# A hybrid decoder layer: q, k and v projected with tokens on the partitions, x transposed before its norm

### What does this kernel compute?

```
h = rmsnorm(x, g_mix);  q(8x64) | k(2x64) | v(2x64) | xr(512) | yr(512) = h @ w_in
q, k = rope16(rmsnorm(q, g_q)), rope16(rmsnorm(k, g_k))     # first 16 of 64 dimensions turned
attn = softmax([q k^T / 8 in a window of 128, sink]) v      # without the sink's column
xc   = conv4(xr) + b
r, i = sigmoid(xc @ w_a + b_a), sigmoid(xc @ w_x + b_x)     # 8 diagonal blocks of 64
a    = exp(-8 r softplus(-lam));  h_t = a h_(t-1) + sqrt(1 - a^2) (i xc)
x   += [rmsnorm(attn), rmsnorm(gelu(yr) * h)] @ w_out
x   += top4_of_32_experts(rmsnorm(x))                       # clamped SwiGLU, 12 MB of weights each
outputs: y, the new k and v rows, the convolution's and the recurrence's states
```

### What does the change do?

- x is transposed raw, as soon as it and the identity (now a transfer of its own, the first) have landed; the gain of the norm is applied per partition when the transposed tiles leave PSUM. The factor of each token is applied behind the projections: as the `scale` of the copy for q, k, v, and as a row broadcast over the partitions (`rs_bc`) for the recurrent inputs.
- The q, k and v columns of `w_in` come first, in four transfers of two contraction tiles each; then the remaining constants, then the other columns.
- q, k and v are projected with `hT` stationary and the weights moving, so that tokens lie on the partitions. The norm is a square and a sum along the free axis, the rotary four VectorE operations on 16 of 64 dimensions. q is turned without its norm: its factor goes into the scale of the softmax's exponential. q and k are then transposed for the scores.
- The sample's scores are computed with 8 heads of a sequence on 8 partitions (four sequences in four groups of 32, two sets), 129 columns with the own key last, and their softmax runs along the free axis.
- The small vectors go out on ScalarE's queue, the copies of the cache to the outputs wait until k is turned, and all eight gates' activations stand behind the softmax's exponentials.

Cut to its core:

```diff
+            sp.dma_start(ident, a["const"][:, 0:P]).then_inc(s_id, 16)
             for i in (1, 2):
                 sp.dma_start(x_row[:, i, :], xp[TOFF[i]:TOFF[i] + P, :]).then_inc(s_x[i], 16)
             sp.dma_start(x_row[0:NS, 0, :], xsm).then_inc(s_x[0], 16)
-            sp.dma_start(con[:, :], a["const"][:, :]).then_inc(s_con, 16)
...
-                sp.dma_start(w_in[:, :, c0:c0 + 256],
-                             a["w_in"][0, :, c0:c0 + 256].rearrange("(k p) n -> p k n", p=P)).then_inc(s_win[j], 16)
+            for j in range(KT // 2):
+                sp.dma_start(w_in[:, 2 * j:2 * j + 2, 0:768],
+                             a["w_in"][0, 2 * P * j:2 * P * j + 2 * P, 0:768].rearrange("(k p) n -> p k n", p=P)
+                             ).then_inc(s_wqkv[j], 16)
+            sp.dma_start(con[:, P:], a["const"][:, P:]).then_inc(s_con, 16)
+            for kt in range(KT):
+                sp.dma_start(w_in[:, kt, 768:D_IN], a["w_in"][0, P * kt:P * kt + P, 768:D_IN]).then_inc(s_wxy, 16)
...
-            sp.wait_ge(S["proj"], 14)
+            sp.wait_ge(S["proj"], 8)
...
# ScalarE
+            for i in (1, 2):
+                act.wait_ge(S["qkv"], i)
+                rstd = small[:, 8 + i:9 + i]
+                then(act.activation(q_sb[:, i - 1].rearrange("p c g d -> p (c g d)"), ps[:, 2 * i - 2, :], ACT.Copy,
+                                    scale=rstd), "qkv_cp")
+                then(act.activation(kv_sb[:, i - 1, :], ps[:, 2 * i - 1, 0:2 * P], ACT.Copy, scale=rstd), "qkv_cp")
...
             act.wait_ge(S["bhalf"], 1)
             for n in range(4):
                 gate(n)
-            act.wait_ge(S["neg_m"], 1)
-            for n, pt in ((1, p1_sb), (0, p0_sb)):
...
+            act.wait_ge(S["s_ptr"], 1)
+            then(act.activation(s_PT, ps[:, 6, 0:256].rearrange("p (i r) -> p i r", i=2), ACT.Copy), "s_pcp")
             for n in range(4, 2 * NC):
                 gate(n)
...
# VectorE
-            then(dve.tensor_scalar(sqq[:, :, :], ps[:, 3:8, 0:T], EPS, None, ALU.add))
-            then(dve.reciprocal(sqq[:, :, :], sqq[:, :, :]), "ivqk")
...
-            then(dve.tensor_tensor(sqq[:, :, :], ps[:, 3:8, 0:T], sinb, ALU.mult))
-            then(dve.tensor_tensor(qk[:, :, :], qk[:, :, :], cosb, ALU.mult))
-            then(dve.tensor_tensor(qk[:, :, :], qk[:, :, :], sqq[:, :, :], ALU.add), "roped")
...
+            def project_copy(n):
+                dve.wait_ge(S["proj"], n + 1)
+                out = xe[:, n, 3:3 + T] if n < 4 else yT[:, n - 4, 0:T]
+                then(dve.tensor_tensor(out, ps[:, FBANK[n], 0:T], rs_bc[:, :], ALU.mult), "f_cp")
...
+            turn(q_sb.rearrange("p n c g d -> p n (c g) d"), (P, 2, 8), cos_q[:, 1:3, :], sin_q[:, 1:3, :], "q_turned")
...
+            then(dve.tensor_reduce(ssq[:, 0:20].rearrange("p (n h) -> p n h", n=2)[:, :, 0:8],
+                                   sq_q.rearrange("p n c g d -> p n (c g) d"), AX, ALU.add))
+            then(dve.tensor_reduce(ssq[0:96, 20:24], sq_s, AX, ALU.add))
+            inv(inv_rms, ssq, 1.0 / HD)
+            then(dve.reciprocal(inv_rms, inv_rms), "ms_qk")
...
# TensorE
+            def qkv(kt):
+                pe.wait_ge(s_wqkv[kt // 2], 16)
+                w_q = w_in[:, kt, 0:512].rearrange("p (g c d) -> p c g d", g=2, c=4)
+                for i in (1, 2):
+                    x = hT[:, kt, TOFF[i]:TOFF[i] + P]
...
+                    pe.matmul(ps[:, 2 * i - 2, :], x, w_q, start=(kt == 0), stop=(kt == KT - 1))
...
+                    mm = pe.matmul(ps[:, 2 * i - 1, 0:2 * P], x, w_in[:, kt, 512:768], start=(kt == 0), stop=(kt == KT - 1))
...
+                for j in range(3):
+                    mm = pe.matmul(ps[32 * j:32 * j + NS, 4, 0:2 * P], hT[:, kt, NP_:T],
+                                   w_in[:, kt, 2 * P * j:2 * P * j + 2 * P], start=(kt == 0), stop=(kt == KT - 1))
...
# TensorE's order behind q, k and v
+            project(0)
+            (cache keys transposed)
+            project(1)
+            (q transposed; waits for k_turned: k, then the sample's q and k)
+            project(2)
+            (sample scores, prompt scores)
+            project(3), project(4), project(5)
+            gates 0 to 3;  sample probabilities transposed;  project(6)
+            gates 4 to 7;  sample probabilities times values;  project(7)
+            (prompt probabilities transposed, attend(0), attend(1))
```

### Where does the old version spend its time?

One profiled execution on the slowest core, in us unless ns is written; L12 is line 12 of the kernel. 1 busy time (PEld: TensorE's weight loads), 2 busy tenths in 40 slices (PEclk: granted clock), 3 DMA queues, 4 the chain that ended last, 5 costly groups with the idle time before them and its releaser, 6 DMA issues.

```text
span 1151.7 us, 14763 instructions
## 1 busy us (share of the span) xinstructions
PE 1069.7 (93%) x5498; PEld 439.4 (38%) x5498; DVE 335.8 (29%) x728; ACT 140.0 (12%) x264; POOL 20.5 (2%) x45
## 2 busy tenths in 40 slices
PE   3978888999999999999999899999998999999997
PEld 2866344333333333333333333333333333333332
DVE  2386448321212122222222212122121212121213
ACT  2227221000000000000000000000000000000000
POOL 5000000000000000000000000000000000000000
PEclk9998896999999998999999999999999999999999
DMA  8923217999999999999999999999999999999991
GB/s 254 377 100 69 99 48 291 405 417 418 418 420 418 420 418 420 418 418 418 419 417 419 417 419 417 420 417 420 416 420 417 419 419 418 420 418 420 415 415 53
DMA packets 83021, 422.10 MB, mean 367 GB/s; under 512 B 7458, under 2 KB 14906, under 8 KB 50215
## 3 DMA queue, kind: packets, MB, share of 16 engines
q1 hardware_dynamic: 81326, 418.25, 89.7%
q0 software_dynamic: 1232, 2.73, 0.8%
q10 hardware_dynamic: 440, 0.83, 0.2%
HBM read 420.46 MB, written 2.33 MB: 367 GB/s over the span
## 4 chain that ended last, share of the span: by engine, by line
PE 60%; DMA 22%; SPq 8%; DVE 4%; ACT 3%; issue 2%; DVEq 0%; ACTq 0%
PE ps L1451 22%; DMA ring<-in_w_gate_up_dram 20%; PE ps L1492 14%; SPq L273 8%; PE ps L1414 5%; PE ps L1378 4%; PE ps L1140 3%; PE ps L1273 3%; DMA regA<-in_w_in_dram 2%; PE ps L1460 2%; PE ps L1114 2%; PE ps L1389 1%; PE ps L1383 1%; ACT regA L608 1%; PE ps L1422 1%
## 5 line engine op out<-in xcount | busy, mean ns | idle before, releaser
L1451 PE MATMUL ps<-ring,regA 128*64 128x512 f32 x2048 | 461.2, 600 | 24.3 <-DMA ring<-in_w_gate_up_dram 22.4
L1451 PEld LDWEIGHTS ps<-ring,regA 128*64 128x64 f32 x2048 | 145.0, 138 | 334.5 <-issue 259.4
L1060 DVE TENSOR_SCALAR regA<-ps 128x512 f32<-128x512 f32 x32 | 22.1, 692 | 427.1 <-PE ps L1460 427.1
L617 ACT ACTIVATE regA<-regA 128x512 f32<-128x512 f32 x32 | 20.1, 630 | 798.9 <-DVE regA L1060 798.9
L1492 PE MATMUL ps<-ring,regA 128*64 128x512 f32 x512 | 113.4, 595 | 0.0
L1077 DVE COPY regA<-ps 64x512 f32<-64x512 f32 x62 | 42.7, 689 | 222.0 <-PE ps L1492 221.0
L1378 PE MATMUL ps<-regA 128*64 128x256 f32 x512 | 64.1, 393 | 0.0
L1045 DVE TENSOR_TENSOR x_row<-x_row,ps 128x512 f32<-128x512 f32 x72 | 46.1, 684 | 58.8 <-PE ps L1414 58.1
L1492 PEld LDWEIGHTS ps<-ring,regA 128*64 128x64 f32 x512 | 36.4, 137 | 65.8 <-issue 65.6
L1414 PE MATMUL ps<-regA 128*128 128x512 f32 (+1 forms) x136 | 59.7, 594 | 1.1 <-DVE regA L1074 1.1
L1140 PE MATMUL ps<-hT_t,regA 128*128 128x264 f32 x224 | 53.5, 399 | 3.7 <-DMA regA<-in_w_in_dram 3.7
(11 more groups left out here) (270 smaller groups left out, 635.8 us busy)
## 6 DMA issues: line engine op xcount, KB each, us to landing
ring<-in_w_gate_up_dram SPq DMA_DIRECT2D x256, 1024.0 KB, 20.7
ring<-in_w_down_dram SPq DMA_DIRECT2D x64, 1024.0 KB, 22.5
regA<-in_w_down_dram SPq DMA_DIRECT2D x16, 1024.0 KB, 19.4
regC<-in_w_down_dram SPq DMA_DIRECT2D x16, 1024.0 KB, 20.2
regD<-in_w_down_dram SPq DMA_DIRECT2D x16, 1024.0 KB, 21.0
hT_t<-in_w_down_dram SPq DMA_DIRECT2D x16, 1024.0 KB, 21.8
regA<-in_w_in_dram SPq DMA_DIRECT2D x7, 1024.0 KB, 12.1
regA<-in_w_out_dram SPq DMA_DIRECT2D x2, 1024.0 KB, 9.8
```

Of the source, the lines that this page charges most:

```text
L1451: mm = pe.matmul(ps[64 * h:64 * h + 64, 1 + n, :], xT[:, kt % 4, 64 * (kt // 4):64 * (kt // 4) + 64], ring[:, kt, 1024 * h + 512 * n:1024 ...
```

### What were the times without the change?

| | |
|---|---|
| time, median of 3 | 1151.42 us |
| profiled execution: its own time, span | 1153.59 us, 1151.7 us |
| mean granted TensorE clock | 0.977 |
| PE, PEld busy | 1069.7 us (93%), 439.4 us (38%) |
| DVE, ACT, POOL busy | 335.8 us (29%), 140.0 us (12%), 20.5 us (2%) |
| DMA | 422.10 MB, 367 GB/s over the span |

### Did it help?

New time over old: 0.9983, so close to no change.

The changed kernel takes 1150.88 us (median of 20 runs, 1148.46 to 1153.54), the kernel before 1152.83 us in the same series (20 runs): ratio 0.9983, interval 0.9975 to 0.999. That is 2 us faster; 17.4 us had been forecast.

The account below looks back on a forecast made before the run. The expert stage was held by its weight stream, which starts after the front. Offsets 20 us earlier, about 4 us given back, saved 16 to 18 us less any output-weight wait: 1134 us, range 1126 to 1143.

Parts of the forecast that it names:

- q, k and v end near 42 us: Front projections: inputs ready near 13 us, eight contraction tiles 25 us, plus 3 us low clock and 1.5 us small transposes.
- The softmax offsets come 20 us earlier: Front, VectorE: turning, norms, transposes, scores and masks take 30 us, so offsets are ready near 72 us instead of 92.95.
- About 4 us go back behind the offsets: Front, before the value matmuls: all eight gate activations and the last two projections now stand ahead, costing about 4 us.
- Saved 16 to 18 us, less what the output weights may wait: Whole front: 16 to 18 us saved, less an unsized wait for output weights requested after the last projection.
- What the front loses the whole run loses, nearly one for one: Front to end: the expert weight stream starts when the front is done, so a shorter front shortens the run almost equally.
- What the prediction feared on the other side: Front: weights land late as before, sample matmuls serial (31 us, not 25), VectorE 10 us more: 1155 us; slower 0.05.

### Why was the prediction wrong?

The forecast was 1134 us (1126 to 1143), faster by 17 us; the kernel takes 1150.88, ratio 0.9983. The direction was right, the size was not.

- *q, k and v end near 42 us.* Nearly right: the projections ran from 13.4 to about 44 us; the three narrow sample matmuls of a contraction tile took about 0.54 us side by side.
- *The softmax offsets come 20 us earlier.* Nearly: 76.3 us against 92.95, 16.6 us earlier. The work on VectorE shrank as forecast (the reciprocal from 8.40 to 0.30 us); q, k and v ended 2 us later than forecast and the way from there to the offsets took 32 us instead of 30.
- *About 4 us go back behind the offsets, as gates and the last two projections stand ahead of the value matmuls.* This step failed: the term was right in kind and far too small. 11.1 us went back (16.6 earlier at the offsets, 5.5 at the value matmuls), and it is the main cause of the small result. The probabilities were ready at 89.25 us, but TensorE, which worked off its queue in the order of the program, had gates 4 to 7, the sample's values (5.1 us in their new form) and the last projection (5.5 us, at a granted clock of 0.68) ahead of their transposes, which began at 101.14. Before gates 0 to 3 it had idled for 3.3 us, with the last two projections still to come. With these two moved ahead of the gates and nothing else changed, the values began at 98.1 us and the kernel took 1144.8 us, 0.9938 of the kernel before. In that trace the way from the offsets to the values was 7.0 us shorter: 3.3 us of idle time, and most of the rest TensorE's clock, granted in full from 81.5 to 103 us instead of 0.84. The clock did not always come with that order: in three traces that have it the values began at 98.1 to 101.1 us, in four with the order of the changed kernel at 104.1 to 105.8. What holds the other 4 of the 11.1 us no run shows; the sample's values, some 5 us, still stood ahead of the transposes.
- *Saved 16 to 18 us, less what the output weights may wait.* The clause was there, but it had no size. The page of the kernel before gives 9.8 us from issue to landing as the median of the first two of their three transfers; after the change all three took 18.3 us from the first issue (101.34 to 119.66). Before, asked for at 104.58 and needed at 124.92, they were hidden; now they bound the output projection at 119.66. That is not a separate main cause: with the weights loaded early and the order left alone nothing was won (0.9994 of the kernel before), and with the projections moved and the weights asked for late nothing either (0.9986). The last projection holds both, since the weights overwrite its operands.
- *What the front loses the whole run loses, nearly one for one.* Right for the front: moving the projections started the stream of expert weights 9.3 us earlier and shortened the traced span by 9.4 us. (That execution was one of the two fastest of five; by the medians the gain was 5 to 6 us.) But the loop did not stay as it was, a term that the prediction had put at nothing. The constants shrank from 1851 floats a partition to 1155, and every tile behind them moved in SBUF, three of the four regions that take down weights among them. Where the stream bounds the loop a pair of experts then took 60.84 us instead of 60.70 (means of seven pairs), and the stretch between the same two marks of the loop, nine pairs, 566.1 us instead of 563.06. With 184 floats of padding behind the constants in SBUF it took 563.2 us again (in a kernel that also had the projections moved), with padding in HBM alone 565.5. So 3 of the 5.7 us that the front had won went back here.

Together, 4.3 us less at the offsets than forecast, 7.1 us more given back behind them and 3.0 us in the loop are 14.4 of the 15.4 us that are missing. What the prediction feared on the other side did not happen: the first weights were there at 13.4 us instead of 26.1, the sample's matmuls of the projection ran side by side, and VectorE's part took 2 us more than forecast, not 10. That the time came out near the 1155 us named for that case is chance.

On the addresses: the constants take 4 x 1851 = 7404 bytes a partition before, 4 x 1155 = 4620 after and, padded, 4 x 1339 = 5356. By these sizes the tiles behind them lie 2784 bytes lower after the change, which is 32 past a multiple of 64, and 2048 lower with the padding, a multiple of 256. The Trainium skill, "DMA: Bandwidth & Descriptors", section "How a descriptor splits into AXI transactions", says that a descriptor that does not start on a multiple of 256 bytes begins with a transaction from the boundary below, whose unused bytes are fetched too and cost beats. It says so of what a transaction reads; here the shifted tiles are written, and no run here shows that the rule carries over. By that page, as an estimate, one more transaction on the 4 KB rows of three of the 24 MB of a pair is at most 3/24 x 1/16 = 0.8%. The traces lie below that: 60.84 us a pair unpadded against 60.66 padded is 0.3%. Which multiple counts was not tried.

With the projections moved and the addresses padded the kernel takes 1142.64 us (0.99), just inside the forecast range. The rest up to 1134 was not tried; the later offsets are some 4 us of it.

### What carries over to other kernels?

When a change makes one engine's part shorter, read at the next engine's queue what stands ahead of the consumer: here 11.1 of the 16.6 us won at the softmax were paid back in TensorE's order, and a load that reused the last projection's operands hung on the same instruction. Put the work that only fills time, and whatever frees memory for a needed load, before the result arrives, not behind it. After a change in the size of any tile, compare the pace of stages that were not touched: a tile that shifts its neighbours in SBUF can cost a long stream some tenths of a per cent.

### What did the hardware show that I had not expected?

- A shift of destination tiles by 2784 bytes, no multiple of 64, slowed a stream of 418 GB/s: by 0.3% a pair of experts (60.84 against 60.66 us), and by 3 us over nine pairs. Eight traces fall into two sets for the same stretch of the loop: 563.0 to 563.2 us (before, and twice with padding in SBUF), 565.5 to 566.4 us (the five others).
- Matmuls with eight result rows are not cheap when the wide operand is the one that moves: the sample's values took 5.1 us (16 calls of 0.31 us), where the form before, with eight columns moving, took about 2.4 us (0.43 and 1.95 us in its trace).
- The output weights move at two rates. GB/s in slices of 0.77 us from 100 us on, after the change:

```profile
GB/s 0 0 0 38 197 202 268 235 197 197 235 240 202 202 218 197 229 208 421 415 388 426 421 366 426 344 55 0 0 0 0 0 0 0 0 0 0 0 0 0
```

  The first 2 MB go into 64 partitions at a time, at some 200 to 240 GB/s, the other 2 MB into 128, at some 400. So the whole takes 18 us, not the 10 us that 4 MB would need at the second rate. That the number of partitions sets the rate was not tried apart from the order of the transfers.
- TensorE's granted clock behind the values differed between executions with the same order of work there: in the stretch from 110 to 119 us it was 0.87 after the change and 0.50 (the lower of its two levels throughout) with the output weights loaded early, and the eight instructions of the first norm sum took 2.05 and 3.88 us. It had idled in waits between short bursts in both. Marks of the front move by 2 us and more with it: the values began at 98.1, 99.1 and 101.1 us in three traces with the last two projections moved.
